# Fillers around the first two mixes, a reordered start and end of a two-layer decoder trunk

### What is the reference?

```python
def rms_norm(x, gain):
    var = jnp.mean(x * x, axis=-1, keepdims=True)
    return x * lax.rsqrt(var + EPS) * gain

def pool_mixer(h, w_groups, scale):          # windows 2, 4, 8, 16 for four channel groups
    cs = jnp.cumsum(h, axis=1)
    for g, win in enumerate(POOL_WINDOWS):
        ...
        parts.append((c - c_shift) / count - h[..., lo:hi])
    diff = jnp.concatenate(parts, axis=-1).reshape(b, s, POOL_GROUPS, POOL_GROUP_DIM)
    y = jnp.einsum('bsgc,gcd->bsgd', diff, w_groups).reshape(b, s, d)
    return y * scale

def reference(x, ...):
    for layer in range(DEPTH):
        h = rms_norm(x, gains[0])
        m = pool_mixer(h, ...) if layer % 2 == 0 else retention(h, ...)
        x = x + rms_norm(m, gains[1])
        h = rms_norm(x, gains[2])
        x = x + rms_norm(conv_glu(h, ...), gains[3])
    return x
```

### Which lines change?

Fillers, 5 products, stand ahead of the mix of tile 0, and 6 ahead of that of tile 1; the fillers at the very start go from 11 to 9. The scale row becomes a tile of 128 rows that VectorE clears first and whose row 0 is loaded, so that the spread multiplies over 128 partitions and not over one; its load waits for the clearing and is issued behind that of tile 1. The heads of the preceding tile are scaled behind the tile's own table, and TensorE waits for them only ahead of their products. One `begin` piece (row r = 0, q = 2) moves ahead of tile 7's turn. The two halves of the last sum of squares are no longer added by VectorE: ScalarE scales one into a bias of the root.

```diff
--- before.py
+++ after.py
@@ -330,7 +330,7 @@
         pw_raw = place("pw_raw", [P, KT, GW], F32, "G", 12 * TILE)
         pw_hi = place("pw_hi", [P, KT, GW], F32R, "G", 16 * TILE)
         pw_lo = place("pw_lo", [P, KT, GW], F32R, "G", 18 * TILE)
-        scale_row = place("scale_row", [1, d], F32, "G", 21 * TILE)
+        scale_rows = place("scale_rows", [P, d], F32, "G", 21 * TILE)
         conv = [place("conv0", [P, 2, SEQ], F32, "T"), place("conv1", [P, 2, SEQ], F32, "G", 17 * TILE)]
         KH = KT // 2
         QUAD = KH * HALF * 4
@@ -462,7 +462,7 @@
         x1_stored = sem("x1_stored")
         edge_in, edge_root, edge_scaled, edge_mixed, edge_done = sems(
             "edge_in edge_root edge_scaled edge_mixed edge_done")
-        small_in, gain_pre_in = sems("small_in gain_pre_in")
+        small_in, gain_pre_in, rows_cleared = sems("small_in gain_pre_in rows_cleared")
         gain_in, eps_done, cols_in, rows_spread = sems("gain_in eps_done cols_in rows_spread")
         band_done, half_squared = sems("band_done half_squared")
         x0_root, mix_scaled, pool_done, d_hi_done, d_split = sems("x0_root mix_scaled pool_done d_hi_done d_split")
@@ -493,7 +493,7 @@
         u_normed, tap2_done, conv2_done, silu2_done, g2_ready, g2_hi_done, g2_split = sems(
             "u_normed tap2_done conv2_done silu2_done g2_ready g2_hi_done g2_split")
         last_root, out_ready, out_done = sems("last_root out_ready out_done")
-        half_ended, last_squared, last_summed = sems("half_ended last_squared last_summed")
+        half_ended, last_squared = sems("half_ended last_squared")
         act_chain, dve_chain, pool_chain = sems("act_chain dve_chain pool_chain")
 
         FIRST_NORM = 5 * KD + 4
@@ -519,6 +519,10 @@
         ADDED_BY_DVE = TT - 2
         HALVED_TILES = 3
         HALVED_ROOTS = 2
+
+        def tables_scaled(t):
+
+            return t + 1 + max(0, min(t, EDGE_FIRST) - 1)
 
         def half_root(t):
             return stat[:, TH + t, 6:8]
@@ -733,8 +737,9 @@
 
             load_tile(0)
             sp.dma_start(mix_m[:, 0:FIRST_TABLES], pool_tables[:, 0:FIRST_TABLES]).then_inc(table_in[0], 16)
-            sp.dma_start(scale_row[:, :], first_row(pool_scale)).then_inc(rows_in[0], 16)
             load_tile(1)
+            sp.wait_ge(rows_cleared, 1)
+            sp.dma_start(scale_rows[0:1, :], first_row(pool_scale)).then_inc(rows_in[0], 16)
             sp.dma_start(small[:, :], small_tables).then_inc(small_in, 16)
             for g in range(G):
                 load_map(g)
@@ -869,7 +874,7 @@
                     add(t, t, x_p[:, t, :], y_stp[:, t % 4, :])
                     pool.wait_ge(x1_done, t + (t < ADDED_BY_DVE))
                 pool.dma_start(x_scr[t], x_p[:, t, :]).then_inc(x_stored[t // TH], 16)
-            pool.wait_ge(mix_scaled, TH)
+            pool.wait_ge(mix_scaled, tables_scaled(TH - 1))
             pool.wait_ge(edge_mixed, 1)
             pool.wait_ge(pw_scaled, G)
             for t in range(TH, TT):
@@ -1112,7 +1117,7 @@
                 last.then_inc(tr_done, 1)
 
 
-            FIRST_IDLE, X2_IDLE = 11, 4
+            FIRST_IDLE, MIX_IDLE, X2_IDLE = 9, (5, 6), 4
 
             def mix_edges():
 
@@ -1126,7 +1131,7 @@
                 last.then_inc(edge_mixed, 1)
 
             def pool_mix(t):
-                pe.wait_ge(mix_scaled, t + 1)
+                pe.wait_ge(mix_scaled, tables_scaled(t))
                 halved = t == HALVED_TILES
                 if t >= 2:
                     pe.wait_ge(d_split, split_parts(0 if t == 2 else t - 1) - halved)
@@ -1139,6 +1144,7 @@
                     last = mm(dst[:, c, :], x_p[:, t, c * P:(c + 1) * P], mix[:, t % 4, g * P:(g + 1) * P],
                               start=(c % (KT // 2) == 0), stop=(t == 0 and c % (KT // 2) == KT // 2 - 1))
                 if 0 < t < EDGE_FIRST:
+                    pe.wait_ge(mix_scaled, tables_scaled(t) + 1)
                     for c in range(KT):
                         g = c // GC
                         last = mm(dst[:, c, 0:WMAX], x_p[:, t - 1, c * P:(c + 1) * P],
@@ -1180,14 +1186,16 @@
             def spread(row, bank):
 
                 for n in range(2):
-                    last = mm(ps[:, bank + n, :], ones[0:1, :], row[:, n * HALF:(n + 1) * HALF], start=True, stop=True)
+                    last = mm(ps[:, bank + n, :], ones[:, :], row[:, n * HALF:(n + 1) * HALF], start=True, stop=True)
                 last.then_inc(rows_spread, 1)
 
             pe.wait_ge(eps_done, 1)
             keep_busy(FIRST_IDLE, 5)
             pe.wait_ge(rows_in[0], 16)
-            spread(scale_row, SCALE_BANK)
+            spread(scale_rows, SCALE_BANK)
+            keep_busy(MIX_IDLE[0], 5)
             pool_mix(0)
+            keep_busy(MIX_IDLE[1], 3)
             pool_mix(1)
             for half in range(2):
                 for t in range(FIRST_PROJECTED):
@@ -1207,6 +1215,7 @@
                     begin(0, 0, 1, 0)
                 if m == TT + 2:
                     begin(0, 0, 1, 1)
+                    begin(0, 0, 0, 2)
                 t = m - 3
                 if 0 <= t < TT:
                     if t == TH + 1:
@@ -1216,9 +1225,9 @@
                     elif t >= 1:
                         pe.wait_ge(a_done, t)
                     transposes(t, y_stp[:, t % 4, :], first_turn_bank(t))
-            for q in (2, 3):
-                for r in range(2):
-                    begin(0, 0, r, q)
+            begin(0, 0, 1, 2)
+            for r in range(2):
+                begin(0, 0, r, 3)
 
 
             pe.wait_ge(yn_done, TT)
@@ -1935,8 +1944,11 @@
                 act.wait_ge(half_ended, n + 1)
                 run(sq_last[:, n * HALF:(n + 1) * HALF], ps[:, 6 + n, :], ACT.Square,
                     accum_out=stat[:, 0, n:n + 1]).then_inc(last_squared, 1)
-            act.wait_ge(last_summed, 1)
-            run(stat[:, 0, 2:3], stat[:, 0, 2:3], ACT.Sqrt, scale=1.0 / d, bias=stat[:, 0, 7:8]).then_inc(last_root, 1)
+                act.wait_ge(last_squared, n + 1)
+                if n == 0:
+                    chain.mark(run(stat[:, 0, 4:5], stat[:, 0, 0:1], ACT.Identity, scale=1.0 / d, bias=stat[:, 0, 7:8]))
+            chain.wait()
+            run(stat[:, 0, 2:3], stat[:, 0, 1:2], ACT.Sqrt, scale=1.0 / d, bias=stat[:, 0, 4:5]).then_inc(last_root, 1)
             act.wait_ge(out_ready, 2)
             act.dma_start(out[:, last_part(1)], y_tok[:, last_part(1)]).then_inc(out_done, 16)
 
@@ -2032,6 +2044,7 @@
 
             dve.memset(ones[:, :], 1.0)
             dve.memset(stat[:, 0, 7:8], EPS).then_inc(eps_done, 1)
+            dve.memset(scale_rows[:, :], 0.0).then_inc(rows_cleared, 1)
             def square_half(t):
                 dve.wait_ge(tile_in[t], 16)
                 right = x_p[:, t, HALF:]
@@ -2054,12 +2067,13 @@
                     dve.wait_ge(band_done, 1)
                     dve.tensor_scalar(mix[:, 0, :], band[:, :], scale, None, ALU.mult).then_inc(mix_scaled, 1)
                     return
-                if t < EDGE_FIRST:
-                    dve.tensor_scalar(before_mix[:, t - 1, :], before_m, stat[:, t - 1, 2:3], None, ALU.mult)
                 groups, table = (a.rearrange("p (g n) -> p g n", g=G) for a in (mix[:, t % 4, :], band[:, :]))
                 dve.tensor_scalar(groups[:, :, 0:WMAX], first_of[t].rearrange("p (g n) -> p g n", g=G),
                                   scale, None, ALU.mult)
                 dve.tensor_scalar(groups[:, :, WMAX:], table[:, :, WMAX:], scale, None, ALU.mult).then_inc(mix_scaled, 1)
+                if t < EDGE_FIRST:
+                    dve.tensor_scalar(before_mix[:, t - 1, :], before_m, stat[:, t - 1, 2:3], None,
+                                      ALU.mult).then_inc(mix_scaled, 1)
 
             def pool_low(t):
                 if t < HALVED_TILES:
@@ -2591,8 +2605,6 @@
             for n in range(2):
                 part = slice(n * HALF, (n + 1) * HALF)
                 dve.wait_ge(last_squared, n + 1)
-                if n == 1:
-                    tt(stat[:, 0, 2:3], stat[:, 0, 0:1], stat[:, 0, 1:2], ALU.add).then_inc(last_summed, 1)
                 chain.mark(tt(y_tok[:, part], ps[:, 6 + n, :], gain_last[:, part], ALU.mult))
             dve.wait_ge(last_root, 1)
             dve.wait_ge(x2_kept, 1)
```

### What does the profiler show before the change?

How to read it: one execution, slowest core, us unless ns; L and a number is a source line. 1 busy time by engine, 2 the same in 40 slices (tenths; PEclk the granted TensorE clock), 3 DMA queues, 4 the chain that set the end, 5 groups by cost and what they waited for, 6 DMA issues and landing times.

```text
span 1085.5 us, 15760 instructions; the slowest of 8 cores (1080.1 to 1085.5 us)
## 1 busy us (share of the span) xinstructions
PE 1075.6 (99%) x6222; PEld 947.8 (87%) x6222; DVE 769.4 (71%) x996; ACT 473.8 (44%) x719; POOL 317.4 (29%) x343
## 2 busy tenths in 40 slices
PE   9999999999999999999999999999999999999997
PEld 8998888888888888888888888898889999999996
DVE  4799999888898898878956868983453402435366
ACT  4864454434344443435543347661216211124365
POOL 3459357466374454110010004110004100301120
PEclk7999999999999999999999999999999999999999
DMA  8431356555544646438858875853238625999892
GB/s 250 175 117 40 108 140 155 141 149 142 131 136 120 175 99 154 128 79 251 242 167 257 245 230 180 261 203 114 94 112 265 214 78 179 333 332 321 288 290 81
DMA packets 69163, 194.74 MB, mean 179 GB/s; under 512 B 8129, under 2 KB 10001, under 8 KB 69090
## 3 DMA queue, kind: packets, MB, share of 16 engines
q1 hardware_dynamic: 50386, 138.51, 40.3%
q0 software_dynamic: 18560, 55.09, 18.8%
q10 hardware_dynamic: 144, 0.13, 0.0%
HBM read 160.68 MB, written 40.89 MB: 186 GB/s over the span
## 4 chain that ended last, share of the span: by engine, by line
PE 93%; DVE 4%; ACT 2%; DMA 1%; issue 0%; SPq 0%; DVEq 0%; ACTq 0%
PE ps L1073 24%; PE ps L1074 24%; PE ps L1075 24%; PE ps L1369 16%; PE ps L1411 1%; DVE ring_lo L2002 1%; PE ps L1139 1%; PE ps L1111 1%; DMA x_p<-in_x 1%; ACT junk L1593 1%; PE ps L1144 0%; DVE y_stp L2018 0%; PE ps L1514 0%; DVE y_st L2018 0%; DVE y_st L2013 0%
## 5 line engine op out<-in xcount | busy, mean ns | idle before, releaser
L1073 PE MATMUL ps<-a_hi,w_hi 128*128 128x512 f32 (+1 forms) x416 | 149.6, 360 | 0.1
L1075 PE MATMUL ps<-a_hi,w_lo 128*128 128x512 f32 (+1 forms) x416 | 148.3, 356 | 0.0
L1074 PE MATMUL ps<-a_lo,w_hi 128*128 128x512 f32 (+1 forms) x416 | 148.2, 356 | 0.0
L1073 PE MATMUL ps<-ring_hi 128*128 128x512 f32 x308 | 120.2, 390 | 0.2 <-DVE ring_lo L2002 0.2
L1074 PE MATMUL ps<-ring_lo,ring_hi 128*128 128x512 f32 x308 | 119.8, 389 | 0.0
L1075 PE MATMUL ps<-ring_hi,ring_lo 128*128 128x512 f32 x308 | 119.8, 389 | 0.0
L2144 DVE SCALAR_TENSOR_TENSOR conv<-u_t,cols,conv 128x1023 f32<-128x1023 f32 x80 | 107.2, 1340 | 17.8 <-ACT conv L1686 16.2
L1073 PE MATMUL ps<-t_hi,sum_hi 128*128 128x512 f32 x240 | 93.4, 389 | 0.0
L1074 PE MATMUL ps<-t_lo,sum_hi 128*128 128x512 f32 x240 | 93.4, 389 | 0.0
L1075 PE MATMUL ps<-t_hi,sum_lo 128*128 128x512 f32 x240 | 93.4, 389 | 0.0
L1073 PEld LDWEIGHTS ps<-a_hi,w_hi 128*128 128x128 f32 x416 | 78.6, 189 | 11.5 <-issue 0.3
(11 more groups left out here) (343 smaller groups left out, 2564.9 us busy)
## 6 DMA issues: line engine op xcount, KB each, us to landing
w_raw<-in_weights SPq DMA_DIRECT2D x94, 512.0 KB, 4.8
raw_more<-in_weights SPq DMA_DIRECT2D x48, 512.0 KB, 8.8
w_own<-in_weights SPq DMA_DIRECT2D x32, 512.0 KB, 7.9
sum_scratch<-conv POOLq DMA_DIRECT2D x52, 256.0 KB, 5.0
w_raw<-in_weights SPq DMA_DIRECT2D x44, 256.0 KB, 4.2
w_raw<-sum_scratch SPq DMA_DIRECT2D x42, 256.0 KB, 4.0
w_raw<-g_scratch SPq DMA_DIRECT2D x32, 256.0 KB, 3.4
g_scratch<-conv POOLq DMA_DIRECT2D x11, 512.0 KB, 5.5
```

Source lines behind the costliest of these rows:

```text
L1073: mm(dst, lhs[0], rhs[0], start=start, stop=False, skip_group_check=more)
L1074: mm(dst, lhs[0], rhs[1], start=False, stop=False, skip_group_check=more)
L1075: return mm(dst, lhs[1], rhs[0], start=False, stop=stop, skip_group_check=more)
```

### What were the times without the change?

| | before |
|---|---|
| median of 3 runs | 1086.24 us (1085.73 to 1107.34) |
| profiled execution | 1087.27 us, span 1085.5 us on its slowest core |
| spans of cores 0 to 7 | 1085.5, 1081.0, 1082.5, 1080.1, 1080.5, 1083.0, 1082.2, 1081.9 us |
| TensorE busy, core 0 | 1075.6 us, 99% of the span |
| VectorE, ScalarE, GpSimd busy | 71%, 44%, 29% |
| granted clock of core 0, 10 to 20 us | 0.50; 0.72 in 20 to 25 us, 1.00 after it |
| granted clock of core 3, 0 to 24 us | 1.00; 0.73 in 24 to 30 us |
| VectorE busy, 50 to 80 us, core 0 | 29.11 of 30 us |

### Faster or slower?

Change in run time: +0.35%.

The changed kernel took 1089.87 us (median of 7 runs), the kernel before, in the same comparison, 1085.73 us: ratio 1.0035, 95% interval 1.0024 to 1.0046. It became slower by some 3.8 us by this ratio of means (the two medians lie 4.1 us apart) where no change was forecast, and lies 0.4 us above the range.

The account below looks back on a forecast made before the run. TensorE, busy 99% of the span, was taken as the bound. The start summed to 26.0 us against the slowest core's 25.96, the piece 0 to -0.3 us, the last root 0.1 us saved: no change, 1086.0 us, range 1082.5 to 1089.5.

Parts of the forecast that it names:

- the spread: TensorE's multiplication of the scale row before the first mix, priced at 2.0 us after the row lands at 8.8 us.
- the lucky cores lose, the slowest stays: At tile 2's mix: every core reaches 26.0 us, equal to core 0's 25.96 and 5 us behind core 3's.
- the slow stretch of one core: Core 0 from about 10 to 23 us at granted clock 0.50; fillers can buy back up to 5.1 us.
- the sum: Start to tile 2's mix: 8.8 + 2.0 + 1.2 + 2.0 + 1.5 + 2.0 + 1.9 + 6.6 = 26.0 us.
- The way to slower: TensorE idles from 5.1 to 9 us ahead of the spread, clock stays low through the mixes: 1090 us; over 2% slower 0.01.
- 1083 us if the row lands by 6 us: At the start: with the scale row there by 6 us, the same sum ends near 23 us, giving 1083 us.

### Why was the prediction wrong?

**The main cause.** The fillers around the first two mixes made the kernel slower. Taking only them out of the changed kernel brought the ratio to the kernel before from 1.0035 to 1.0011, 2.6 of 3.8 us; adding only them to the kernel before cost 1.8 us (ratio 1.0017, 95% interval 1.0007 to 1.0026). They are eleven 128x128 products that held TensorE for 2.55 us at full clock (1.21 us for five, 1.34 us for six), and they stand in TensorE's program order, so they run whether a gap is there or not. The gap that they were put into, ahead of the second mix, was 0.4 us on a core with full clock, 0.7 us on the one with the low clock, and nothing on three of the eight. TensorE is busy 99% of the span: added alone, the fillers put the start of tile 2's mix off by 2.2 us on the median core, and the mean span grew by 1.9 us.

**The step that failed: "the lucky cores lose, the slowest stays".** The prediction priced the fillers rightly (2.7 us) and set them, with the late row, against the slow stretch of one core, on which they could buy back up to 5.1 us. It took that core for the one that sets the time. The first half held: on six cores the mix of tile 2 started 1.6 to 6.2 us later, on one 0.8 us earlier, on the one with the slow stretch 1.8 us earlier. The second half did not, for three reasons.

First, the slow core is there only in some executions. The profiled one had a mean granted clock of 0.993; a core at that clock or below was found in 12 of 27 executions of the kernel before on one chip and in 8 of 19 on another. On the first chip the slowest span was 1085.3 us in the median with such a core, like the profiled 1085.5, and 1083.3 us without one (1085.5 and 1084.4 us on the other). In executions without one the cores that lose are the slowest ones.

Second, averting the stretch brought no more full-speed time on average where only the fillers were added. None of 9 executions then had such a core, but the mean granted clock over all cores was 0.9968 beside 0.9970: in the profile six of eight cores ran at 0.86 to 0.93 between 10 and 20 us, where in the kernel before one ran at 0.50, three at 0.76 to 0.93 and four at 1.00. In the whole change the mean rose from 0.9970 to 0.9980, which is 0.001 x 1085 = 1.1 us at full speed, against 2.55 us paid on every core; the two means come from different occasions, and the record leaves the first slow stretch out (see the last section). Nor are the fillers needed to avert it: it was also absent from 10 executions of the kernel before with the late row alone, and from 9 of the changed kernel without the fillers.

Third, even beside a slow core the sum was too small. It put the mix of tile 2 at 26.0 us on every core; in the profile it came at 22.8 to 27.1 us, and on the slowest core at 26.84. The term that was mis-sized is the spread: 2.0 us in the sum, 3.4 us there, as it ran at about half speed; the other terms together were 0.6 us shorter than forecast. Those 0.9 us, and 1.1 us behind that mix (the piece, below), make up the 2.0 us between the two profiled slowest cores (1085.5 and 1087.5 us). Over all executions the slowest span of the changed kernel was 1088.2 us in the median, against 1084.6 us in the 27 of the kernel before.

The Trainium skill, TensorE: Matmul & The Clock Gate, Part 1: The HAM clock gate, says that the same kernel may show different numbers of slow products at its start from run to run. The trace agrees between cores: within one execution of the kernel before, the spread took 1.98 us on core 0 and 3.78 us on core 5. That the long stretch further on falls on one core and not on another (0.50 between 10 and 20 us on core 0, 1.00 on core 3) is what this trace shows; what decides it stays open.

**The two side forecasts.** The way to slower that the prediction named, an idle stretch ahead of the spread and then a low clock through the mixes, was to give 1090 us, close to the measured 1089.87. The idling came, but the low speed stayed with the spread: on the core that waited longest, the mixes took 1.95 us each, as at full clock. The number is near by luck. The other, 1083 us if the row lands by 6 us, was tried by putting the row's load and spread back: the row was there by 5.5 us on all cores and the mix of tile 2 started at 23.3 us on the median core, as forecast, but the time was 1088.8 us. The start had been rightly summed; turning it into a time by the one slow core was wrong.

**The late scale row.** The prediction had the row landing at 8.8 us, and this was right for the worst cores: the spread started at 5.9 to 8.9 us, after up to 3.6 us of idling. But its price was put as if it were the same with or without fillers. Put alone into the kernel before, the late row cost nothing (ratio 0.9999, 0.9989 to 1.0009); put back to its old place in the changed kernel it gave back about 1.6 us (1.0035 to 1.0020, with overlapping intervals). Why the two differ is argued and not shown. Without the fillers around the mixes a part of the delay, 0.4 to 0.7 us, falls into the time in which the second mix would wait for its table; with fillers that wait is gone and the row's lateness shows. Another part is the clock: with nine fillers at the start and the row late, TensorE goes idle at 5.3 us, on six of eight cores before it has reached full speed, and the spread took 3.0 to 3.2 us on average over the cores in the three kernels built so, against 2.2 us with the row early and 2.5 us with the row late behind eleven fillers. The sum had 2.0 us for it. The Trainium skill, DMA: Bandwidth & Descriptors, Queues, rings and completion order, says that each DMA engine takes the descriptors of one queue in ring order; by that rule a small load issued behind a 512 KB one starts behind it, and the traces agree: the 4 KB row issued behind tile 1, only 0.5 us later than ahead of it, let TensorE start the spread at 5.9 to 8.9 us, and the row issued ahead of it was there by 4.8 to 5.5 us on all eight cores.

**The piece ahead of tile 7's turn.** Moving one piece of the MLP's first products ahead of that turn, to fill an idle 0.8 us of TensorE, was forecast at 0 to -0.3 us, and this was wrong in sign. The prediction saw that the turn comes 2.1 us later and that the last pieces would wait (0.7 us). It stopped there: VectorE, which had been busy 97% of the 30 us before, idles 1.88 us for the late turn and then has its whole queue behind it, and the split of the next weights, `w_lo`, holds TensorE for another 1.2 us. By the waits the move costs 0.7 + 1.2 - 0.8 = 1.1 us. Taken back alone it gave 0.6 us in the mean span and about 1 us by the ratios; put alone into the kernel before, the mean span rose by 0.7 us, a ratio of 1.0007 that is not clear of 1.

**The last root.** Dropping VectorE's addition ahead of it was forecast to save 0.1 us, and the trace shows just under that: the addition of 0.16 us ahead of VectorE's last product is gone, the product still holds the reciprocal.

**How the parts add up.** By the ratios of parts put alone into the kernel before: fillers 0.17%, piece 0.07%, late row -0.01%, together 0.23% of 0.35%. The missing 0.12%, 1.3 us, is of the size of what the row costs once fillers are there. Each interval is about 0.1% wide to either side, so this last step is a fit and not proof. The two fillers fewer at the start are in that remainder as well: they and the order in which the heads are scaled were not tried alone.

### What carries over to other kernels?

A filler in an in-order queue is not free because there is a gap: here eleven fillers of 2.55 us in a gap of 0.4 us put the next mix off by 2.0 us, while the slow stretch that they avert came in under half of the executions. Put a filler ahead only if the wait behind it is reliably as long, and price both over all cores of several executions, not with the slowest core of one profile. And before a small idle ahead of a hand-over is filled with a longer piece, follow the engine that receives the hand-over to the next thing that it owes.

### What did the runs show of the hardware that was not expected?

The recorded granted clock does not tell of the slow stretch at the very start. On core 7 of the changed kernel every stretch of the first 30 us has a granted clock of 1.00:

```profile
4.00:8.00 4.00, 1.33 (x7) 1.04 (x5) 1.50 (x5) 1.02 (x3) 1.21 (x5) 1.00 0.93 243
8.00:12.00 4.00, 3.34 (x4) 1.50 (x5) 1.80 (x7) 1.02 (x3) 0.00 (x0) 1.00 0.99 283
```

(stretch, its length, TensorE, its weight loads, VectorE, ScalarE, GpSimd, granted clock, DMA share, GB/s). Yet its timeline has

```profile
1.13 4.21 PE L1184 MATMUL ps<-ones 128*128 128x128 f32 x18 [1.13 <-DVE stat L2046]
8.66 3.78 PE L1189 MATMUL ps<-scale_rows,ones 128*128 128x512 f32 x4 [3.32 <-DMA scale_rows<-in_pool_scale]
```

The first 18 records took 4.21 us, 0.23 each, where twelve of the same later took 1.50 us, 0.125 each; the spread's four took 3.78 us where two other cores took 1.98. Both ratios, 1.9, are near that of the two levels, 1.2 and 2.4 GHz, so by these lengths the array had not left the lower one when it went idle for 3.32 us. At the start of a kernel the length of a known product is the clock to read.
